# Router logits of a hybrid mixer and mixture-of-experts layer: one 128x128 product per slice, or two 128x64 products on the column halves of the array

### Which function is being tuned?

```python
x = x + jnp.matmul(mix, w_out)                       # 1024 x 1024
h = rms_norm(x, norm_ffn)
grp_logits = jnp.matmul(h, w_group) + b_group        # 4 groups
exp_logits = jnp.matmul(h, w_expert) + b_expert      # 32 experts
grp_idx = jnp.argmax(grp_logits, axis=-1)            # then the top 2 experts of that group
...
y = sum over the two experts e of gate_e * (silu(h @ w_gate[e]) * (h @ w_up[e])) @ w_down[e]
out = rms_norm(x + y, norm_final)
```

### Which lines change?

Each logits product becomes two: tokens 0 to 63 as stationary operand write partitions 0 to 63 of the bank, tokens 64 to 127 write partitions 64 to 127. The router weights stream once for each half. The semaphores stay where they were, and nothing else differs.

```diff
                     for kt in kts:
                         if kt % 4 == 0:
                             pe.wait_ge(S["turned"], 2 * i + kt // 4 + 1)
-                        ins = pe.matmul(log_bank(i)[:, 0:RW], x2t[:, i % 2, kt, :], wr[:, kt, :], start=kt == 0, stop=kt == KT - 1)
+                        for c0 in (0, 64):
+                            ins = pe.matmul(log_bank(i)[c0:c0 + 64, 0:RW], x2t[:, i % 2, kt, c0:c0 + 64], wr[:, kt, :], start=kt == 0, stop=kt == KT - 1)
                     if kts[-1] == KT - 1:
                         ins.then_inc(S["log"], 1)
```

### What did one profiled run look like?

How to read it: one execution, slowest core, us unless ns; L and a number is a source line. 1 busy time by engine, 2 the same in 40 slices (tenths; PEclk the granted TensorE clock), 3 DMA queues, 4 the chain that set the end, 5 groups by cost and what they waited for, 6 DMA issues and landing times. The chain is left out here.

```text
span 1462.1 us, 22581 instructions
## 1 busy us (share of the span) xinstructions
PE 1294.7 (89%) x9231; PEld 766.1 (52%) x9231; DVE 548.2 (37%) x1121; ACT 369.4 (25%) x669; POOL 109.7 (8%) x164
## 2 busy tenths in 40 slices
PE   7997989898869989999999949999799999999940
PEld 4444666665635548576575834555344544445410
DVE  3336344444310146665556732334211212112118
ACT  4264424242210242341525311111111111111103
POOL 0000000000000010010100100000222222222100
PEclk9998989899779999999999969999799999999985
DMA  5200100000030010100100309000699998899617
GB/s 204 63 0 1 32 16 2 2 2 2 3 102 0 15 30 2 30 16 15 30 2 0 117 4 317 40 33 15 225 322 322 333 325 310 307 323 321 250 73 307
DMA packets 114578, 164.92 MB, mean 113 GB/s; under 512 B 12246, under 2 KB 97724, under 8 KB 109372
## 3 DMA queue, kind: packets, MB, share of 16 engines
q1 hardware_dynamic: 105276, 146.86, 28.9%
q0 software_dynamic: 9216, 16.80, 3.1%
HBM read 155.24 MB, written 25.17 MB: 123 GB/s over the span
## 5 line engine op out<-in xcount | busy, mean ns | idle before, releaser
L750 PE MATMUL bank<-hT_or_x,gdn_w 128*128 128x512 f32 x384 | 175.5, 594 | 2.1 <-ACT gdn_raw L649 2.1
L1653 PE MATMUL bank<-rt_w_out,mixT 128*128 128x512 f32 x256 | 116.4, 605 | 5.7 <-DMA rt_w_out<-w_out 5.7
L2001 PE MATMUL bank<-w_gate_up_early,ex_xt 128*128 128x512 f32 x256 | 114.3, 600 | 1.8 <-DVE ex_xt L2112 1.8
L2001 PE MATMUL bank<-mixT,ex_xt 128*128 128x512 f32 x256 | 112.5, 592 | 0.0
L750 PEld LDWEIGHTS bank<-hT_or_x,gdn_w 128*128 128x128 f32 x384 | 68.6, 191 | 68.2 <-issue 64.6
L1075 PE MATMUL bank<-hT_or_x,rwkv_w 128*128 128x512 f32 x192 | 89.8, 607 | 0.0
L2075 ACT ACTIVATE ex_xt<-bank 128x512 f32<-128x512 f32 x32 | 19.1, 597 | 274.3 <-PE bank L1995 274.3
L2150 DVE COPY ex_hid_t<-bank 128x256 f32<-128x256 f32 x32 | 13.6, 424 | 187.7 <-PE bank L2006 187.7
L2001 PEld LDWEIGHTS bank<-w_gate_up_early,ex_xt 128*128 128x128 f32 x256 | 49.1, 193 | 63.7 <-issue 63.7
L2001 PEld LDWEIGHTS bank<-mixT,ex_xt 128*128 128x128 f32 x256 | 48.7, 190 | 61.2 <-issue 61.2
L1070 PE MATMUL bank<-arena 64*64 64x64 f32 x1280 | 74.8, 247 | 4.5 <-ACT arena L1342 2.7
(11 more groups left out here) (392 smaller groups left out, 1929.9 us busy)
## 6 DMA issues: line engine op xcount, KB each, us to landing
w_gate_up_early<-moe_w_gate SPq DMA_DIRECT2D x16, 1024.0 KB, 5.7
w_gate_up_early<-moe_w_up SPq DMA_DIRECT2D x16, 1024.0 KB, 10.2
w_down_early<-moe_w_down SPq DMA_DIRECT2D x16, 1024.0 KB, 12.2
mixT<-moe_w_gate SPq DMA_DIRECT2D x16, 1024.0 KB, 5.8
mixT<-moe_w_up SPq DMA_DIRECT2D x16, 1024.0 KB, 10.3
ex_w_down<-moe_w_down SPq DMA_DIRECT2D x16, 1024.0 KB, 12.1
fin_y<-expert_rows SPq DMA_DIRECT2D x8, 1024.0 KB, 13.2
gdn_w<-w_in SPq DMA_DIRECT2D x12, 512.0 KB, 3.8
```

Source lines behind the costliest of these rows:

```text
L750: ins = pe.matmul(self.bank[b0 + half][:], wqkv[:, m, kt, :], self.hT[:, kt, half * HALF:(half + 1) * HALF], start=kt == 0, stop=kt == KT - 1)
L1653: ins = pe.matmul(bank[2 * (i % 2) + half][:], self.mixT[:, kt, i * P:(i + 1) * P], wo[:, kt, half * HALF:(half + 1) * HALF], start=kt == ...
L2001: ins = pe.matmul(bank[gb][:], xt[:, b, kt, :], W[w][0][:, kt, :], start=kt == 0, stop=kt == KT - 1)
```

### What were the times without the change?

| what | before |
|---|---|
| median of 3 runs | 1463.44 us (1463.39 to 1463.61) |
| profiled execution, its own time | 1463.9 us |
| its span in the profile | 1462.1 us |
| TensorE matmul (PE), busy | 1294.7 us, 89% |
| TensorE weight load (PEld), busy | 766.1 us, 52% |
| VectorE, ScalarE, GpSimd, busy | 548.2, 369.4, 109.7 us |
| logits, matmul passes | 128, median 283 ns each |
| logits, weight loads | 128, median 192 ns each |

### What happened to the run time?

The kernel needs nearly the same time, 0.3% less.

| what | before | after |
|---|---|---|
| median | 1462.47 us (1461.38 to 1463.61, 8 runs) | 1458.66 us (1456.01 to 1460.39, 8 runs) |
| profiled execution, its own time | 1463.9 us | 1457.85 us |
| its span | 1462.1 us | 1456.0 us |
| logits, matmul passes | 128 | 256, median 229 ns each |
| logits, weight loads | 128 | 256, median 138 ns each |

The ratio is 0.997, with an interval of 0.996 to 0.9979: 3.8 us faster between the medians, 0.26%. That lies 0.64 us under the predicted range. The range had been set from a median of 3 runs, 1463.44 us; over the 8 runs the kernel before itself is 0.97 us lower.

What follows compares the result with a forecast made beforehand. TensorE was taken to bound the kernel from 903 to 1010 us. Seven groups give 2.7 us and the last perhaps 0.2, 2.9 us at best; with a little allowed for slower pairs, 1461.0 us, range 1459.3 to 1466.8.

Steps and rivals of the forecast that it cites:

- TensorE bounds the stretch: From 903 to 1010 us TensorE is busy all 107.00 us, so time the logits give up comes off the end.
- The load of the stationary columns sets the 107 ns of a pass: In each logits pass, loading 128 weight columns, not streaming 40 columns, was taken to set the 107 ns.
- Whether the halves overlap decides: In the logits groups, column halves loading and multiplying side by side would make a group 16 x 63 ns = 1.0 us.
- the rival: Logits halves load one after the other, a pair stays 107 ns, nine round trips cost 3.0 us: 1466.4 us; slower, chance 0.25.
- A pair costs 63 ns: Each pair of half-width logits passes takes 63 ns, read from 64x64 products on opposite corners, 641.06 to 643.07.
- a round trip of the tiling 0.33 us: Around each logits group, changing the array's tiling and back costs about 0.33 us.
- a group goes from 1.71 to 1.33 us: Each logits group becomes 0.38 us shorter; seven groups on the full engine give 2.7 us.
- The split last block gives perhaps 0.2 us: The last logits group, split around a transpose, has 8 passes exposed from 1017.65 and gives perhaps 0.2 us.
- A little was allowed for a pair slower than the diagonal ones: Logits pairs might be slower than 64x64 pairs on opposite corners; a little was allowed against 2.9 us, giving 1461.0 us.

### Why the direction was right and the time outside the range

The main cause: the two column halves of the array load weights and multiply side by side, although they share all 128 rows. A group of logits that cost 16 passes of 107 ns (1.71 us) became 16 pairs of 58 ns and about 0.25 us for changing the tiling of the array and back, 1.18 us in all. With the very same narrow passes ordered one half after the other, so that they could overlap only where the halves meet, a group took 1.78 us instead of 1.06 and the kernel 1464.59 us beside 1463.10 for the kernel before, a ratio of 1.0013 (1.0003 to 1.0023): nothing of the gain is left.

Point by point, as the prediction put it:

- *TensorE bounds the stretch, so what the logits give up comes off the end.* Right. It is still busy for all of 903 to 1010 us at a granted clock of 1.00, and the routing shrank by 4.27 us in the traces, with 3.8 us between the medians.
- *The load of the stationary columns sets the 107 ns of a pass, not the 40 streamed columns.* Right. Half as many weight columns on one half alone took 58 ns a pass, and streaming 64 columns instead of 40 made a pair at most 1 ns longer.
- *Whether the halves overlap decides, and the rival was that they load one after the other, 1466.4 us.* They overlap. The chance given to a slower kernel was 0.25, and the most weight, 0.43, lay on a change within 0.2%; it was 0.26%. Putting the halves one after the other by the order of the instructions came close to the rival's kernel, and it was slower than before by 1.5 us (0.13%), less than the rival's 3.0 us.
- *A pair costs 63 ns and a round trip of the tiling 0.33 us, so a group goes from 1.71 to 1.33 us, 0.38 less.* This is the step that failed, in size. Each block became 0.53 us shorter, so the group's net cost is 1.71 - 0.53 = 1.18 us. Sixteen pairs of 58 ns are 0.93 us of it, which leaves 0.25 us for the round trip: each term was some 0.07 to 0.08 us too large. Both had been read from rows of an earlier stage, 64x64 products on opposite corners of the array, and these rows hold more than the term. The 63 ns were 64 passes from 641.06 to the next row at 643.07, a 128x128 product, so a change of tiling lies in the interval, and so does a first step of 0.11 us. Inside that row (kernel before, 641.50 to 642.70) the step is 58 ns, 25 pairs with 24 steps in 1.62 - 0.23 us:

```profile
641.28 1.62 PE L419 MATMUL bank<-gdn_work 64*64 64x64 f32 x50
```

  So a pair on column halves with the same rows was not slower than one on corners with different rows, but just as fast. Of the 0.33 us, 0.16 were what a row of 32 narrow passes (639.90 to 641.06, behind a 128x128 product) took over 1.00 us. Most of that is a wait for data: the first weight load behind the row waited 0.15 us for ScalarE, which copies the products just made. The same row with 64x64 passes on both sides, and so no change of tiling at either end, is followed by the same wait and takes 1.11 us (652.34 to 653.45). PEld behind the two rows, then the second row itself:

```profile
641.06 1.95 PEld L419 LDWEIGHTS bank<-gdn_work 64*64 64x64 f32 x64 [0.15 <-ACT gdn_work L471]
...
653.45 0.66 PEld L419 LDWEIGHTS bank<-gdn_work 64*64 64x64 f32 x20 [0.15 <-ACT gdn_work L471]
```

```profile
652.34 1.10 PE L437 MATMUL bank<-gdn_work 64*64 64x64 f32 x32
```

  In the routing no such wait follows a group of logits. There, cutting each group in two, with a slice of the output product between the halves, made the block 0.33 us longer (16.76 to 17.09), the forecast's number; but about 0.08 us of that comes with any such break in the output product, also without a change of tiling, so it agrees with the 0.25. Seven groups at 0.15 us more than forecast are 1.05 us.
- *The split last block gives perhaps 0.2 us, as only its second half is exposed.* Too small: it gave 0.51 us. The second half gave 0.31 (1017.65 to 1018.56 before, 1011.23 to 1011.83 after). The first half was not hidden either: the transpose that the end waits for is issued behind it on the same engine, so 0.20 us came from there.
- *A little was allowed for a pair slower than the diagonal ones.* It took 0.5 us off a sum of 2.9 and moved the point the wrong way, as both kinds of pair step at 58 ns. The three together make 4.2 us out of 2.4.

That the time lies outside the range, and not only off its point, also owes something to the kernel before. The low end, 1459.3 us, is 4.1 us under the 1463.44 us that the forecast started from, and the measured 3.8 us would have been inside. But over 8 runs the kernel before had a median of 1462.47 us, 0.97 us lower, and the time lies 0.64 us below the range. The gain itself was still 1.4 us larger than the 2.4 us forecast.

Of the 6.1 us between the two profiled spans, 2.54 us had arisen ahead of the first logits, in instructions that the change leaves alone. They say nothing of the change.

### What carries over to other kernels?

When a product streams few columns behind a wide weight load, splitting the stationary operand over the two column halves can nearly halve its cost (107 to 58 ns here), but only if neighbouring instructions alternate between the halves; the same pieces in the other order gave back everything. Charge each stretch of split products one round trip of the tiling (0.25 us here, 0.33 us where a longer product is broken up for it), so keep such products together. When a rate is read from a row's start to the next row's start, a change of tiling or a wait ahead of the next row is inside it; a stretch from the middle of the row gives the rate alone.

### What did the runs show of the hardware that was not expected?

- Two 128x64 column halves that read the same 128 rows overlapped as fully as 64x64 corners that read different rows: 58 ns from pair to pair in both. A half that worked alone took the same 58 ns for each single pass, so the second half's pass came at no further cost.
- One half after the other is nearly break-even: the block's period was 17.48 us against 17.29 with full-width passes, only 0.19 us more. A lone pass at 58 ns is not much over half of the full array's 107 ns, and where the halves meet some three passes overlapped (8 passes in 0.46 us, where a lone half has 5).
- No weight load is pulled ahead from the output product to the narrow passes: 0.76 us without a load ahead of the first narrow one, 0.24 us where the tiling stays. It was the same 0.76 us with the halves one after the other and with the groups cut in two.
